# Splitting the first u chunk inside routing, in the buffers that held routing's weights, in a one-core diffusion block with retrieved experts

## The chip, the core and the metric

The kernel runs on one core of a Trainium2 chip. Its time is the device time of that core in microseconds (us). A core has TensorE (matmuls, "PE"; its weight loads "PEld"), VectorE ("DVE"), ScalarE ("ACT"), GpSimd ("POOL") and SyncE ("SP"), which here only issues DMA transfers. The engines run their own instruction streams and meet through semaphores.

## What is computed

One transformer-like layer over 1024 latent tokens of width 1024 (and 256 context tokens): token mixing by neighbourhood attention and a recurrence, then channel mixing by retrieval from 128 x 128 experts. The change touches the second half:

```python
def peer(h, w_q, keys, u, v):
    q = (h @ w_q).reshape(B, S, PEER_HEADS, 2, PEER_HALF)
    s = jnp.einsum('bshpd,hpkd->bshpk', q, keys)
    top_s, top_i = lax.top_k(s, PEER_TOPK)
    ...
    best_s, pos = lax.top_k(cand_s, PEER_TOPK)
    expert = jnp.take_along_axis(cand_i, pos, axis=-1)
    gate = jax.nn.softmax(best_s, axis=-1)
    ...
        act = jax.nn.gelu(jnp.einsum('td,thkd->thk', hc, u[ec]))
        return jnp.einsum('thk,thkd->td', gc * act, v[ec])
```

For each of 8 heads a token takes its 16 best out of 2 x 128 keys, then the 16 best of their sums; that names 128 experts per token, each a row of u (dotted with the token, then gelu) and a row of v (summed with the gates).

## The kernel before, in words

A float32 product is made of three matmuls (`product3`, lines 82 to 86): each operand is split into a high part, rounded by a copy on ScalarE, and a low part, the rest, which VectorE subtracts. So a weight chunk that has landed needs one ScalarE and one VectorE instruction before TensorE can use it.

The stages follow one another, each a block of instruction streams with a barrier of all engines behind it. Three of them matter here.

*Routing* (`project_and_route`) makes the queries with 16 weight chunks ("units" u = 0 to 15, after 8 chunks of another projection) and selects the 16 best keys of each half. Weights go through two buffers each, `raw`, `w_hi`, `w_lo`, that belong to a pool freed behind routing. Per unit VectorE splits the low part of the weight two units ahead (`low`, line 1368) and then selects (`top16`, lines 1214 to 1225, then a cast, line 1411). SyncE loads the weights in order, stores two token tiles (`tok_scr`), waits for all selections, and stores the lists (`best_scr`, `place_scr`, lines 1311 and 1312). The barrier follows.

*The u stage* (`activate_and_select`) computes act = gelu(tokens x u) for 6 of 8 token tiles densely, in 128 chunks c of 128 experts: SyncE loads a chunk of u (512 KB), ScalarE makes `u_hi` (`high`), VectorE `u_lo` (`low`, line 1706), TensorE runs 48 matmuls of 384 columns, ScalarE evicts. A chunk's high split waits until TensorE is done with the chunk three before (three places, `RING`), its low split follows two chunks ahead of TensorE. Between these, VectorE finishes the selection of the token tiles, part by part, in an order fixed by `selection_plan`, and uses the rows that GpSimd gathers by indirect DMA (line 1643, six places) for the two tiles that are not dense.

*The last stage* (`combine`) multiplies act by the gates and by v, chunk by chunk. For two tiles GpSimd issues, per expert, one look-up (line 1990) and one fetch of a row of v (line 1997); a fetch waits until the row R places before has been used (line 2038, VectorE), with R = 8.

Of the kernel before, what the change touches and what calls it, by code (L numbers as in the profile page):

```python
# [26 lines left out]
F32 = mybir.dt.float32  # L27
F32R = mybir.dt.float32r
BF16 = mybir.dt.bfloat16
U32 = mybir.dt.uint32  # L30
ALU = mybir.AluOpType
# [3 lines left out]
P = 128  # L35
D = 1024
KD = D // P
# [1190 lines left out]
def project_and_route(nc, io, keep):  # L1228
# [6 lines left out]
    with ExitStack() as ctx:  # L1235
# [44 lines left out]
        def weight(n):  # L1280
            return io["w_out"][n] if n < KD else io["w_pq"][n - KD]

        @block.sync
        def _(sp):
# [18 lines left out]
            sp.dma_start(keys, io["keys"].rearrange("p (u n) -> p u n", u=UNITS)).then_inc(keys_in, 16)  # L1303
            for n in range(KD + LOADED + 2, WEIGHTS):
                load(n)
# [12 lines left out]
        def _(act):  # L1318
# [32 lines left out]
            for u in range(UNITS):  # L1351
                for c, (c0, c1) in enumerate(split_columns(T)):
                    act.wait_ge(half_done, 2 * u + c + 1)
                    if u >= 2:
                        act.wait_ge(s_ready, u - 1)
                    nc.scalar.activation(q[:, u % 2, c0:c1], acc[:, u % 2, c0:c1], ACT.Copy).then_inc(q_done, 1)
                    if u == 1 and c == 0:
                        token_rows(1)
                if u + 2 < UNITS:
                    high(KD + u + 2)  # L1360
                if u == 0:
                    token_rows(0)

        @block.vector
        def _(dve):
# [37 lines left out]
            for u in range(UNITS):  # L1403
                if u + 2 < UNITS:
                    low(KD + u + 2)
                hold(dve, s_ready, u + 1, passed)
                s = score[:, u % 2].rearrange("p (t n) -> p t n", t=TT)
# [125 lines left out]
def activate_and_select(nc, io, keep):  # L1533
# [12 lines left out]
    with ExitStack() as ctx:  # L1546
        m = Pool(nc, ctx, "s")
        u_raw = m.sb("u_raw", [P, 2, KD, P])
        u_hi = m.sb("u_hi", [P, RING, KD, P], F32R)
        u_lo = m.sb("u_lo", [P, RING, KD, P], F32R)  # L1550
        a = m.sb("a", [P, 2, TD])
# [36 lines left out]
        block = ctx.enter_context(nc.Block())  # L1588

        @block.sync  # L1590
        def _(sp):
            def u_load(c):
                if c >= 2:
                    sp.wait_ge(u_lo_done, c - 1)
                sp.dma_start(u_raw[:, c % 2], io["u"][c].rearrange("p (k n) -> p k n", k=KD)).then_inc(u_in[c % 2], 16)
# [7 lines left out]
            def gates_out(b):  # L1603
                sp.wait_ge(g_copied, PER_BLOCK * (b + 1))
                sp.dma_start(io["gm_scr"][b], gm[:, b % 2]).then_inc(g_stored[b % 2], 16)

            sp.dma_start(iota[:], io["iota"]).then_inc(consts_in, 16)
            sp.dma_start(ident[:], io["ident"]).then_inc(consts_in, 16)
            sp.dma_start(lane[:], io["lane"]).then_inc(consts_in, 16)
            chosen_load(0)  # L1610
            u_load(0)
            u_load(1)
            for g in range(GATHERED):
                sp.dma_start(tok[:, g], io["tok_scr"][g]).then_inc(tok_in, 16)
            u_load(2)
            u_load(3)
# [30 lines left out]
        def _(act):  # L1647
            def high(c):
                act.wait_ge(u_in[c % 2], 16 * (c // 2 + 1))
                if c >= RING:  # L1650
                    act.wait_ge(a_ready, c - RING + 1)
                nc.scalar.activation(u_hi[:, c % RING], u_raw[:, c % 2], ACT.Copy).then_inc(u_hi_done, 1)

# [22 lines left out]
            def activated(g):  # L1676
                act.wait_ge(used, SEL * (g + 1))
                nc.scalar.activation(dots[:, g], dots[:, g], ACT.Gelu_apprx_tanh).then_inc(dots_gelu, 1)

            act.wait_ge(consts_in, 48)  # L1680
            for c in range(AHEAD):
                high(c)
            for c in range(NK):
# [19 lines left out]
        def _(dve):  # L1703
            def low(c):
                dve.wait_ge(u_hi_done, c + 1)
                nc.vector.tensor_tensor(u_lo[:, c % RING], u_raw[:, c % 2], u_hi[:, c % RING].bitcast(F32), ALU.subtract).then_inc(u_lo_done, 1)  # L1706

# [135 lines left out]
            nc.vector.memset(keep.y[:], 0.0).then_inc(y_zero, 1)  # L1843
            for c in range(AHEAD):
                low(c)
# [20 lines left out]
        def _(pe):  # L1866
            def quarter(c, q):
                s, n = c % 2, c % RING
                if q == 0:
                    pe.wait_ge(u_lo_done, c + 1)  # L1870
                    if c >= 2:
                        pe.wait_ge(act_done, c - 1)
                for k in range(q * (KD // 4), (q + 1) * (KD // 4)):
                    for h in range(2):
                        cols = slice(h * W, (h + 1) * W)
                        last = product3(nc, ps_a[:, s, h, 0:W], u_hi[:, n, k], u_lo[:, n, k], keep.dense_hi[:, k, cols], keep.dense_lo[:, k, cols],
                                        k == 0, k == KD - 1)
                if q == 3:
                    last.then_inc(a_ready, 1)
# [9 lines left out]

            def selected(d):  # L1890
                pe.wait_ge(step, BEFORE[DENSE_CHOICES[d] + 1])
                if d >= 1:
# [4 lines left out]

            pe.wait_ge(consts_in, 48)
            for c in range(NK):
# [10 lines left out]
def combine(nc, io, keep):  # L1910


    RING = 4
    R = 8
    BANKS = 2 * BOTH
# [8 lines left out]
    with ExitStack() as ctx:  # L1924
# [7 lines left out]
        ident = m.sb("ident", [P, P])  # L1932
        row = m.sb("row", [P, R, D])
        looked = m.sb("looked", [P, LOOKED, SEL])
# [11 lines left out]
            "consts_in", "used", "w_done", "y_zero", "y_left", "y_right", "turned"))  # L1946
        block = ctx.enter_context(nc.Block())
        row_chunks = NK - FIRST
        units_upto = [0 if c < FIRST else UNITS * (c - FIRST + 1) // row_chunks for c in range(NK)]
# [35 lines left out]
        def _(gp):  # L1985
# [7 lines left out]
            def fetch(n):  # L1993
                t, k = n % LOOKED, n // LOOKED
                if n >= R:
                    gp.wait_ge(used, n - R + 1)
                gp.indirect_dma_start(out=row[:, n % R], out_offset=None, in_=io["v_rows"],  # L1997
                                      in_offset=bass.IndirectOffsetOnAxis(ap=keep.expert[:, GATHERED + t, k:k + 1], axis=0)).then_inc(row_in[n % R], 16)
# [23 lines left out]
        def _(dve):  # L2022
# [5 lines left out]
            def unit(n):  # L2028
# [7 lines left out]
                else:  # L2036
                    dve.wait_ge(used, n - LOOKED + 1)
                nc.vector.scalar_tensor_tensor(out=y[:, t], in0=row[:, n % R], scalar=w[:, t, k:k + 1], in1=y[:, t],  # L2038
                                               op0=ALU.mult, op1=ALU.add).then_inc(used, 1)
# [67 lines left out]
def build(nc, io):  # L2107
    with ExitStack() as ctx:
# [21 lines left out]
        keep.dense_hi = b.sb("dense_hi", [P, KD, TD], F32R)  # L2130
        keep.dense_lo = b.sb("dense_lo", [P, KD, TD], F32R)
        with ExitStack() as routed:
            r = Pool(nc, routed, "routed")
            keep.gathered_hi = r.sb("gathered_hi", [P, KD, TG], F32R)
            keep.gathered_lo = r.sb("gathered_lo", [P, KD, TG], F32R)
            with ExitStack() as merged:
                g = Pool(nc, merged, "merged")
                keep.mg_hi, keep.mg_lo = (g.sb(x, [P, KD, T], F32R) for x in ("mg_hi", "mg_lo"))
                keep.raw = g.sb("raw", [P, 2, KD, P])
                keep.w_hi, keep.w_lo = (g.sb(x, [P, 2, KD, P], F32R) for x in ("w_hi", "w_lo"))  # L2140
                merge(nc, io, keep)
# [98 lines left out]
```

## Time and profile before

| | |
|---|---|
| time, median of 3 runs | 3629.02 us (3623.06 to 3631.27) |
| time of the profiled execution | 3625.86 us |
| its span, first to last instruction | 3624.1 us |
| TensorE busy in the span | 3279.6 us (90%) |
| VectorE busy | 2471.8 us (68%) |
| GpSimd busy | 1350.5 us (37%) |
| mean granted clock of TensorE | 0.953 of 2.4 GHz |

The stages can be told apart by the names in the rows: `p_` belongs to routing, `s_` to the u stage, `c_` to the last one, `back_` and `merged_` to buffers that outlive a stage. A granted clock of 0.50 is 1.2 GHz, 1.00 is 2.4 GHz. Times of rows are us from the start of the span, and busy times of engines overlap.

### The profile page before, as it was taken

How to read it: one execution, taken by the hardware profiler on the slowest of the kernel's cores; microseconds unless marked ns; L12 is line 12 of the kernel's file. 1: busy time of each engine (PE TensorE's matmuls, PEld its weight loads, DVE VectorE, ACT ScalarE, POOL GpSimd, SP SyncE). 2: the span in 40 equal slices, each digit the busy share in tenths (PEclk: the TensorE clock that was granted, in tenths of full speed). 3: DMA queues.
4: the chain of work that ended last, by engine and by line, in shares of the span. 5: the costliest groups of instructions: out<-in, count | busy, mean ns of one | idle time of the engine just before them, and what ended most of it. 6: DMA issues, size and time to landing. Idle time of an engine off the chain costs nothing. (4 is left out here: it accounts for less than half of the span.)

```text
span 3624.1 us, 47830 instructions
## 1 busy us (share of the span) xinstructions
PE 3279.6 (90%) x18306; PEld 2875.8 (79%) x18306; DVE 2471.8 (68%) x4437; ACT 1414.7 (39%) x2526; POOL 1350.5 (37%) x1028
## 2 busy tenths in 40 slices
PE   5899999799589899699999999999996989888888
PEld 2677777688478789699999999999995767676777
DVE  5134344378643478688878878888885777677778
ACT  3134344277521321146655555556541222222222
POOL 0000000000000000034656566555556888888884
PEclk8999999899789999899999999999998999999999
DMA  7411210111133311268999899999999999999997
GB/s 282 156 62 45 74 59 30 51 47 56 64 129 113 128 36 48 89 227 294 359 365 365 325 383 392 329 362 376 329 334 340 362 324 320 317 328 318 327 314 289
DMA packets 314883, 828.71 MB, mean 229 GB/s; under 512 B 35104, under 2 KB 115360, under 8 KB 309152
## 3 DMA queue, kind: packets, MB, share of 16 engines
q1 hardware_dynamic: 195872, 422.82, 32.9%
q0 software_dynamic: 118784, 402.85, 30.3%
q8 instruction: 145, 2.38, 0.3%
q14 instruction: 82, 0.67, 0.1%
HBM read 712.82 MB, written 112.72 MB: 228 GB/s over the span
## 5 line engine op out<-in xcount | busy, mean ns | idle before, releaser
L1643 POOL DMA_INDIRECT s_row<-in_u_rows,back_expert x256 | 352.4, 1377 | 1818.6 <-DVE back_expert L1816 1555.5
L84 PE MATMUL s_ps_a<-back_dense_hi,s_u_hi 128*128 128x384 f32 x2048 | 701.1, 342 | 39.3 <-DVE s_u_lo L1706 39.3
L86 PE MATMUL s_ps_a<-back_dense_hi,s_u_lo 128*128 128x384 f32 x2048 | 690.3, 337 | 0.0
L85 PE MATMUL s_ps_a<-back_dense_lo,s_u_hi 128*128 128x384 f32 x2048 | 689.7, 337 | 0.0
L84 PE MATMUL c_ps_y<-back_dense_hi 128*128 128x512 f32 x1024 | 416.5, 407 | 114.6 <-DVE back_dense_lo L2063 83.9
L2038 DVE SCALAR_TENSOR_TENSOR c_y<-c_row,c_w,c_y 128x1024 f32<-128x1024 f32 x256 | 328.5, 1283 | 192.6 <-DMA c_row<-in_v,back_expert 179.3
L1643 POOL DMA_INDIRECT s_row<-in_v,back_expert x256 | 335.9, 1312 | 249.1 <-DVE back_y L1840 195.4
L84 PEld LDWEIGHTS s_ps_a<-back_dense_hi,s_u_hi 128*128 128x128 f32 x2048 | 389.3, 190 | 40.1 <-issue 34.1
L85 PE MATMUL c_ps_y<-back_dense_lo,back_dense_hi 128*128 128x512 f32 x1024 | 411.0, 401 | 0.0
L86 PE MATMUL c_ps_y<-back_dense_hi,back_dense_lo 128*128 128x512 f32 x1024 | 410.0, 400 | 0.0
L85 PEld LDWEIGHTS s_ps_a<-back_dense_lo,s_u_hi 128*128 128x128 f32 x2048 | 389.1, 190 | 0.0
L86 PEld LDWEIGHTS s_ps_a<-back_dense_hi,s_u_lo 128*128 128x128 f32 x2048 | 388.2, 190 | 0.0
L1840 DVE SCALAR_TENSOR_TENSOR back_y<-s_row,s_w,back_y 128x1024 f32<-128x1024 f32 x256 | 320.6, 1283 | 80.9 <-DMA s_row<-in_v,back_expert 71.7
L1997 POOL DMA_INDIRECT c_row<-in_v,back_expert x256 | 339.1, 1325 | 79.1 <-issue 76.2
L1829 DVE SCALAR_TENSOR_TENSOR s_row<-s_row,s_tok 128x1024 f32<-128x1024 f32 x256 | 306.5, 1222 | 88.7 <-DMA s_row<-in_u_rows,back_expert 79.8
L1990 POOL DMA_INDIRECT c_looked<-act_scratch,back_place x256 | 322.9, 1261 | 88.4 <-issue 77.7
L84 PEld LDWEIGHTS c_ps_y<-back_dense_hi 128*128 128x128 f32 x1024 | 199.6, 195 | 177.8 <-issue 109.7
L2016 ACT ACTIVATE back_dense_hi<-c_a 128x512 fp32r<-128x512 f32 x128 | 81.0, 633 | 610.2 <-DVE c_a L2055 488.0
L1696 ACT ACTIVATE s_a<-s_ps_a 128x768 f32<-128x768 f32 x128 | 104.2, 814 | 450.3 <-PE s_ps_a L86 401.3
L86 PEld LDWEIGHTS c_ps_y<-back_dense_hi,back_dense_lo 128*128 128x128 f32 x1024 | 199.6, 195 | 43.8
L85 PEld LDWEIGHTS c_ps_y<-back_dense_lo,back_dense_hi 128*128 128x128 f32 x1024 | 199.9, 195 | 40.9
L1666 ACT ACTIVATE s_one<-s_apart,s_sel_t,s_neg_t 128x128 f32<-128x128 f32 x512 | 210.3, 485 | 19.3 <-PE s_ps_g L1887 17.6
(331 smaller groups left out, 6496.5 us busy)
## 6 DMA issues: line engine op xcount, KB each, us to landing
s_u_raw<-in_u SPq DMA_DIRECT2D x128, 512.0 KB
c_v_raw<-in_v SPq DMA_DIRECT2D x128, 512.0 KB
act_scratch<-s_a SPq DMA_DIRECT2D x128, 384.0 KB
gm_scratch<-s_gm SPq DMA_DIRECT2D x16, 2048.0 KB
c_a<-act_scratch SPq DMA_DIRECT2D x128, 256.0 KB
c_g<-gm_scratch SPq DMA_DIRECT2D x32, 1024.0 KB
a_w<-in_w_ada SPq DMA_DIRECT2D x24, 1024.0 KB, 7.8
gate_scratch<-at_gate SPq DMA_DIRECT2D x32, 256.0 KB, 2.0
```

The costliest lines, as they stand in the source:

```text
L84: nc.tensor.matmul(out, w_hi, x_hi, start=first, stop=False)
L85: nc.tensor.matmul(out, w_hi, x_lo, start=False, stop=False)
L86: return nc.tensor.matmul(out, w_lo, x_hi, start=False, stop=last)
L1643: gp.indirect_dma_start(out=row[:, n % R], out_offset=None, in_=table, in_offset=bass.IndirectOffsetOnAxis(ap=keep.expert[:, g, k:k + 1], ...
L1666: nc.scalar.activation(one1[:, g % 2, i], apart[:, g % 2, i], ACT.Relu, scale=neg_t[:, b, 2, t:t + 1], bias=sel_t[:, b, 2, t:t + 1]).then_ ...
L1696: nc.scalar.activation(a[:, c % 2].rearrange("p (h t) -> p h t", h=2), ps_a[:, c % 2, :, 0:W], ACT.Gelu_apprx_tanh).then_inc(act_done, 1)
L1829: nc.vector.scalar_tensor_tensor(out=row[:, n % R], in0=row[:, n % R], scalar=1.0, in1=tok[:, g], op0=ALU.mult, op1=ALU.mult, accum_out=do ...
L1840: nc.vector.scalar_tensor_tensor(out=keep.y[:, g], in0=row[:, n % R], scalar=w[:, g, k:k + 1], in1=keep.y[:, g], op0=ALU.mult, op1=ALU.add ...
L1990: gp.indirect_dma_start(out=looked[:, t, k:k + 1], out_offset=None, in_=table, in_offset=bass.IndirectOffsetOnAxis(ap=keep.place[:, t, k:k ...
L1997: gp.indirect_dma_start(out=row[:, n % R], out_offset=None, in_=io["v_rows"], in_offset=bass.IndirectOffsetOnAxis(ap=keep.expert[:, GATHER ...
L2016: nc.scalar.activation(wa_hi[:, s], a[:, s], ACT.Copy).then_inc(wa_hi_done, 1)
L2038: nc.vector.scalar_tensor_tensor(out=y[:, t], in0=row[:, n % R], scalar=w[:, t, k:k + 1], in1=y[:, t], op0=ALU.mult, op1=ALU.add).then_inc ...
```

## The change

The buffers `raw`, `w_hi` and `w_lo` move into the pool that lasts to the end. In routing, the SyncE queue loads u chunks 0 and 1 behind the last weights, ScalarE makes the high part of chunk 0 behind unit 14, VectorE its low part ahead of the selection of unit 15, and ScalarE waits at the end of the block for chunk 1's landing. The u stage uses these buffers for two of its three places (a new pair, `third_hi` and `third_lo`, is the third), starts TensorE on chunk 0 without a wait, splits from chunk 1 on, issues the first lists and chunk 2 ahead of the constants, and TensorE waits for the constants only ahead of the transposes (`selected`). The last stage has seven row places, two of them in `raw` and five of its own. The core of the diff:

```diff
@@ project_and_route
-            return io["w_out"][n] if n < KD else io["w_pq"][n - KD]
+            return io["w_out"][n] if n < KD else io["w_pq"][n - KD] if n < WEIGHTS else io["u"][n - WEIGHTS]
...
-            for n in range(KD + LOADED + 2, WEIGHTS):
+            for n in range(KD + LOADED + 2, WEIGHTS + 2):
                 load(n)
...
-                if u + 2 < UNITS:
+                if u + 2 <= UNITS:
                     high(KD + u + 2)
...
+            act.wait_ge(raw_in[(WEIGHTS + 1) % 2], 16 * ((WEIGHTS + 1 - LOADED) // 2 + 1))
...
                 if u + 2 < UNITS:
                     low(KD + u + 2)
+                if u == UNITS - 1:
+                    low(WEIGHTS)
@@ activate_and_select
+        def u_hi(c):
+            return keep.w_hi[:, c % RING] if c % RING < 2 else third_hi[:]
...
             def u_load(c):
-                if c >= 2:
-                    sp.wait_ge(u_lo_done, c - 1)
+                if c >= 3:
+                    sp.wait_ge(u_lo_done, c - 2)
...
+            chosen_load(0)
+            u_load(2)
             sp.dma_start(iota[:], io["iota"]).then_inc(consts_in, 16)
             sp.dma_start(ident[:], io["ident"]).then_inc(consts_in, 16)
             sp.dma_start(lane[:], io["lane"]).then_inc(consts_in, 16)
-            chosen_load(0)
-            u_load(0)
-            u_load(1)
             for g in range(GATHERED):
                 sp.dma_start(tok[:, g], io["tok_scr"][g]).then_inc(tok_in, 16)
-            u_load(2)
             u_load(3)
...
+            for c in range(1, AHEAD):
+                high(c)
             act.wait_ge(consts_in, 48)
-            for c in range(AHEAD):
-                high(c)
...
                 if q == 0:
-                    pe.wait_ge(u_lo_done, c + 1)
+                    if c >= 1:
+                        pe.wait_ge(u_lo_done, c)
...
             def selected(d):
+                pe.wait_ge(consts_in, 48)
...
-            pe.wait_ge(consts_in, 48)
             for c in range(NK):
@@ combine
-    R = 8
+    R = 7
...
+        def row(n):
+            return own[:, n % R - 2] if n % R >= 2 else keep.raw[:, n % R].rearrange("p k n -> p (k n)")
@@ build
+        keep.raw = b.sb("raw", [P, 2, KD, P])
+        keep.w_hi, keep.w_lo = (b.sb(x, [P, 2, KD, P], F32R) for x in ("w_hi", "w_lo"))
```

Three places show how the instructions stand. On SyncE in routing, behind the loads of the query weights (`in_w_pq`; `merged_raw` before, `back_raw` now, is `raw`):

```order
 L1303 DMA p_sums<-in_keys 128x2048
-L1288 DMA merged_raw<-in_w_pq 128x1024 x12
+L1288 DMA back_raw<-in_w_pq 128x1024 x12
+L1288 DMA back_raw<-in_u 128x1024 x2
 L1308 DMA tok_scratch<-p_x 128x1024 x2
 L1311 DMA best_scratch<-p_x 128x256
```

Two loads of u now stand between the last weight and the token stores. On SyncE behind the barrier, before:

```order
L1607 DMA s_iota<-in_iota 128x128
L1608 DMA s_ident<-in_ident 128x128
L1609 DMA s_lane<-in_lane 128x2
L1600 DMA s_chosen_best<-best_scratch 128x256
L1601 DMA s_chosen_place<-place_scratch 128x256
L1595 DMA s_u_raw<-in_u 128x1024 x2
L1614 DMA s_tok<-tok_scratch 128x1024 x2
L1595 DMA s_u_raw<-in_u 128x1024 x3
L1624 DMA act_scratch<-s_a 128x768
```

The same place on SyncE now:

```order
L1608 DMA s_chosen_best<-best_scratch 128x256
L1609 DMA s_chosen_place<-place_scratch 128x256
L1603 DMA back_raw<-in_u 128x1024
L1617 DMA s_iota<-in_iota 128x128
L1618 DMA s_ident<-in_ident 128x128
L1619 DMA s_lane<-in_lane 128x2
L1621 DMA s_tok<-tok_scratch 128x1024 x2
L1603 DMA back_raw<-in_u 128x1024 x2
```

Chunks 0 and 1 are gone from here, and the lists and chunk 2 are the first issues. On VectorE at the end of routing, before: the last instructions of unit 14, then unit 15, the jump out of the barrier, and the u stage's first instructions:

```order
L1411 CAST p_x<-p_place 128x8x16
L1214 MAX p_x<-p_score 128x8 x8
L1217 MATCH_REPLACE p_x<-p_x,p_score 128x128 x8
L1219 MAX_INDEX p_place<-p_x,p_score 128x8 x8
L1222 MAX p_x<-p_x 128x8 x8
L1225 MAX_INDEX p_place<-p_x 128x8 x8
L1411 CAST p_x<-p_place 128x8x16
L1235 UNCONDITIONAL_BRANCH
L1702 UNCONDITIONAL_BRANCH
L1843 MEMSET back_y 128x2048
L1706 TENSOR_TENSOR s_u_lo<-s_u_raw,s_u_hi 128x1024 x3
```

The same stretch of VectorE now:

```order
L1414 CAST p_x<-p_place 128x8x16
L1369 TENSOR_TENSOR back_w_lo<-back_raw,back_w_hi 128x1024
L1214 MAX p_x<-p_score 128x8 x8
L1217 MATCH_REPLACE p_x<-p_x,p_score 128x128 x8
L1219 MAX_INDEX p_place<-p_x,p_score 128x8 x8
L1222 MAX p_x<-p_x 128x8 x8
L1225 MAX_INDEX p_place<-p_x 128x8 x8
L1414 CAST p_x<-p_place 128x8x16
L1235 UNCONDITIONAL_BRANCH
L1709 UNCONDITIONAL_BRANCH
L1850 MEMSET back_y 128x2048
L1713 TENSOR_TENSOR back_w_lo<-back_raw,back_w_hi 128x1024
L1713 TENSOR_TENSOR s_third_lo<-back_raw,s_third_hi 128x1024
```

One low split (`back_w_lo`, chunk 0 of u) has moved from behind the jump to the front of unit 15's selection.

## Rows read from the trace of the kernel before

**Rows 1.** Busy time by stage: stretch, length, busy us per engine, clock, DMA share, GB/s.

```profile
1513.00:2755.00 1242.00, 1202.59 (x7180) 1197.11 (x7180) 1043.77 (x1692) 662.49 (x1434) 687.22 (x511) 0.98 0.91 338
...
2779.00:3609.00 830.00, 741.94 (x3072) 594.28 (x3072) 626.10 (x704) 202.75 (x258) 652.78 (x503) 0.96 0.93 325
```

**Rows 2.** Timeline of TensorE at three places: start, duration, instruction, idle before it.

```profile
1477.55 2.01 PE L1458 MATMUL p_score<-p_sums,p_x 128*128 128x128 f32 x16
1513.49 0.66 PE L84 MATMUL s_ps_a<-back_dense_hi,s_u_hi 128*128 128x384 f32 x1 [33.93 <-DVE s_u_lo L1706]
...
2779.11 0.76 PE L84 MATMUL c_ps_y<-back_dense_hi 128*128 128x512 f32 x1 [26.68 <-DVE back_dense_lo L2057]
```

**Rows 3.** Timeline of VectorE around the barrier behind routing.

```profile
1482.68 1.68 DVE L1214 MAX8 p_x<-p_score 128x8 f32<-128x128 f32 x8 [0.26 <-DVE p_x L1411]
...
1503.98 1.76 DVE L1843 MEMSET back_y<- 128x2048 f32 x1 [10.97 <-PEq L1490]
1512.12 2.43 DVE L1706 TENSOR_TENSOR s_u_lo<-s_u_raw,s_u_hi 128x1024 fp32r<-128x1024 f32 x2 [6.37 <-ACT s_u_hi L1652]
1517.85 1.22 DVE L1706 TENSOR_TENSOR s_u_lo<-s_u_raw,s_u_hi 128x1024 fp32r<-128x1024 f32 x1 [3.30 <-ACT s_u_hi L1652]
1518.99 1.15 DVE L1758 TENSOR_TENSOR s_cand<-s_chosen_best 128x512 f32<-128x512 f32 x2
...
1526.09 1.22 DVE L1706 TENSOR_TENSOR s_u_lo<-s_u_raw,s_u_hi 128x1024 fp32r<-128x1024 f32 x1 [2.09 <-ACT s_u_hi L1652]
```

**Rows 4.** Timeline of SyncE behind that barrier: DMA issues.

```profile
1503.48 0.33 SPq L1607 DMA_DIRECT2D s_iota<-in_iota  x1
...
1505.75 0.91 SPq L1595 DMA_DIRECT2D s_u_raw<-in_u  x2
```

**Rows 5.** Timeline of ScalarE: the split of u chunk 0.

```profile
1511.03 1.06 ACT L1652 ACTIVATE s_u_hi<-s_u_raw 128x1024 fp32r<-128x1024 f32 x1 [32.68 <-DMA s_u_raw<-in_u]
```

**Rows 6.** Stretches of the first two u chunks and of the last stage's start.

```profile
1513.40:1524.20 10.80, 10.71 (x49) 10.74 (x50) 7.00 (x28) 2.34 (x2) 0.00 (x0) 0.78 0.48 156
1524.20:1532.50 8.30, 8.30 (x50) 8.30 (x49) 6.26 (x39) 1.76 (x2) 0.00 (x0) 1.00 0.31 111
2779.10:2784.20 5.10, 5.09 (x12) 4.03 (x13) 4.58 (x6) 2.21 (x3) 4.19 (x4) 0.50 1.09 345
```

**Rows 7.** DMA issues of two transfers: count, KB each, median us from issue to landing.

```profile
s_tok<-tok_scratch SPq DMA_DIRECT2D x2, 512.0 KB, 6.9
...
s_iota<-in_iota SPq DMA_DIRECT2D x1, 64.0 KB, 1.7
```

**Rows 8.** Waits in the u stage: us in total, times, longest.

```profile
POOL s_row L1643 <- DVE s_row L1829: 216.5, 95, 26.1
...
PE s_ps_a L84 <- DVE s_u_lo L1706: 39.3, 3, 33.9
```

**Rows 9.** Waits from 1500 to 1600 us.

```profile
POOL s_row L1643 <- DVE s_row L1829: 27.9, 3, 26.1
DVE s_u_lo L1706 <- ACT s_u_hi L1652: 15.5, 5, 6.4
```

**Rows 10.** Timeline at the end of the u stage, TensorE and VectorE.

```profile
2752.08 0.34 PE L86 MATMUL s_ps_a<-back_dense_hi,s_u_lo 128*128 128x384 f32 x1
...
2760.38 3.79 DVE L1840 SCALAR_TENSOR_TENSOR back_y<-s_row,s_w,back_y 128x1024 f32<-128x1024 f32 x3 [0.77 <-DMA s_row<-in_v,back_expert]
```

**Rows 11.** Lines 1997 (fetches) and 2038 (their use): duration, first and last start, idle time.

```profile
L1997 POOL DMA_INDIRECT c_row<-in_v,back_expert x256: 937/1427/2642, 2789.4 to 3584.7; - x128
...
  issue: 76.2, 250
  DVE c_y L2038: 2.9, 6
...
L2038 DVE SCALAR_TENSOR_TENSOR c_y<-c_row,c_w,c_y x256: 1270/1284/1331, 2796.3 to 3600.8; 128x1024 f32<-128x1024 f32 x128
```

**Rows 12.** Timeline of GpSimd near its last fetches.

```profile
3579.96 1.14 POOL L1997 DMA_INDIRECT c_row<-in_v,back_expert  x1 [0.66 <-DVE c_y L2038]
```

More of the change, by code:

```diff
@@ L1547, in activate_and_select @@
         m = Pool(nc, ctx, "s")
-        u_raw = m.sb("u_raw", [P, 2, KD, P])
-        u_hi = m.sb("u_hi", [P, RING, KD, P], F32R)
-        u_lo = m.sb("u_lo", [P, RING, KD, P], F32R)
+        u_raw = keep.raw
+        third_hi, third_lo = (m.sb(x, [P, KD, P], F32R) for x in ("third_hi", "third_lo"))
         a = m.sb("a", [P, 2, TD])
@@ L1588, in activate_and_select, with u_lo @@
         block = ctx.enter_context(nc.Block())
+        def u_hi(c):
+            return keep.w_hi[:, c % RING] if c % RING < 2 else third_hi[:]
+        def u_lo(c):
+            return keep.w_lo[:, c % RING] if c % RING < 2 else third_lo[:]
         @block.sync
@@ L1648, in high @@
             def high(c):
-                act.wait_ge(u_in[c % 2], 16 * (c // 2 + 1))
+                if c >= 2:
+                    act.wait_ge(u_in[c % 2], 16 * (c // 2))
                 if c >= RING:
                     act.wait_ge(a_ready, c - RING + 1)
-                nc.scalar.activation(u_hi[:, c % RING], u_raw[:, c % 2], ACT.Copy).then_inc(u_hi_done, 1)
+                nc.scalar.activation(u_hi(c), u_raw[:, c % 2], ACT.Copy).then_inc(u_hi_done, 1)
             def gated_rows(g):
@@ L1704, in low @@
             def low(c):
-                dve.wait_ge(u_hi_done, c + 1)
-                nc.vector.tensor_tensor(u_lo[:, c % RING], u_raw[:, c % 2], u_hi[:, c % RING].bitcast(F32), ALU.subtract).then_inc(u_lo_done, 1)
+                dve.wait_ge(u_hi_done, c)
+                nc.vector.tensor_tensor(u_lo(c), u_raw[:, c % 2], u_hi(c).bitcast(F32), ALU.subtract).then_inc(u_lo_done, 1)
             def turned_in(d):
@@ L1843, in _ @@
             nc.vector.memset(keep.y[:], 0.0).then_inc(y_zero, 1)
-            for c in range(AHEAD):
+            for c in range(1, AHEAD):
                 low(c)
@@ L1867, in quarter @@
             def quarter(c, q):
-                s, n = c % 2, c % RING
+                s = c % 2
                 if q == 0:
-                    pe.wait_ge(u_lo_done, c + 1)
+                    if c >= 1:
+                        pe.wait_ge(u_lo_done, c)
                     if c >= 2:
@@ L1875, in quarter @@
                         cols = slice(h * W, (h + 1) * W)
-                        last = product3(nc, ps_a[:, s, h, 0:W], u_hi[:, n, k], u_lo[:, n, k], keep.dense_hi[:, k, cols], keep.dense_lo[:, k, cols],
+                        last = product3(nc, ps_a[:, s, h, 0:W], u_hi(c)[:, k], u_lo(c)[:, k], keep.dense_hi[:, k, cols], keep.dense_lo[:, k, cols],
                                         k == 0, k == KD - 1)
@@ L1932, in combine @@
         ident = m.sb("ident", [P, P])
-        row = m.sb("row", [P, R, D])
+        own = m.sb("own", [P, R - 2, D])
         looked = m.sb("looked", [P, LOOKED, SEL])
@@ L1996, in fetch @@
                     gp.wait_ge(used, n - R + 1)
-                gp.indirect_dma_start(out=row[:, n % R], out_offset=None, in_=io["v_rows"],
+                gp.indirect_dma_start(out=row(n), out_offset=None, in_=io["v_rows"],
                                       in_offset=bass.IndirectOffsetOnAxis(ap=keep.expert[:, GATHERED + t, k:k + 1], axis=0)).then_inc(row_in[n % R], 16)
@@ L2037, in unit @@
                     dve.wait_ge(used, n - LOOKED + 1)
-                nc.vector.scalar_tensor_tensor(out=y[:, t], in0=row[:, n % R], scalar=w[:, t, k:k + 1], in1=y[:, t],
+                nc.vector.scalar_tensor_tensor(out=y[:, t], in0=row(n), scalar=w[:, t, k:k + 1], in1=y[:, t],
                                                op0=ALU.mult, op1=ALU.add).then_inc(used, 1)
@@ L2138, in build @@
                 keep.mg_hi, keep.mg_lo = (g.sb(x, [P, KD, T], F32R) for x in ("mg_hi", "mg_lo"))
-                keep.raw = g.sb("raw", [P, 2, KD, P])
-                keep.w_hi, keep.w_lo = (g.sb(x, [P, 2, KD, P], F32R) for x in ("w_hi", "w_lo"))
                 merge(nc, io, keep)
```

## The prediction

> **What bounds the kernel now.** I read the busy time by stage first [rows 1], then the last instructions of routing and the first of the next stage on each engine [rows 2 to 5], then the waits inside that stage and its end [rows 8 to 10], and last the final stage's gathers [rows 11, 12].
>
> From 1513 to 2755 us, the stage over the 128 chunks of u ("the u stage"), TensorE is busy 1202.6 of 1242 us at a granted clock of 0.98 [rows 1]: TensorE paces it, 8.3 us a chunk at full clock [rows 6]. Ahead of it stands a gap. Routing's last matmuls begin at 1477.55 and last 2.01 us; the u stage's first begins at 1513.49, after 33.93 us of idleness that a split on VectorE ended [rows 2]. What fills it, in order: VectorE selects the last routing unit, from 1482.68 [rows 3]; SyncE stores the selected lists; all engines meet in a barrier; SyncE's first issue behind it comes at 1503.48, and five issues later, at 1505.75, u chunk 0 [rows 4]; ScalarE splits off its high part at 1511.03 [rows 5], VectorE its low part at 1512.12 [rows 3]; TensorE starts. Of the 33.9 us, 23.9 lie ahead of SyncE's 1503.48 and 10.0 behind it. Only the 10.0 are within the change's reach.
>
> **The change, part by part.**
>
> *Chunk 0 split in routing.* Two loads of u join routing's SyncE queue. They wait for the low splits of routing's last two weights, which stand ahead of the selections of units 12 and 13, so they land long before the barrier. Behind them the two token stores are issued later; nothing reads them before the barrier, and the list stores behind wait for unit 15's selection anyway. ScalarE's added high split (1.06 us [rows 5]) follows its copies of unit 14, well ahead of the low one. VectorE's added low split stands ahead of the selection of unit 15, and there VectorE is on the path: it idles 0.26 us only, for its own result [rows 3]. The nearest price is the distance from such a split's start to the next instruction's, 1517.85 to 1518.99 = 1.14 us [rows 3]; bounds 0.9 (it covers the 0.26) and 1.22 (its duration). I take 1.14: lists, barrier and SyncE's first issue move from 1503.48 to 1504.62.
>
> *TensorE's start behind the barrier.* Chunk 0 then needs nothing more, and the wait for the constants has moved to the transposes, the first of them in the ninth chunk. What remains is the way from the barrier to the first instruction, which no row shows for a TensorE that has its data. Nearest rows: VectorE's clearing of y at 1503.98, 0.50 us behind SyncE's first issue [rows 3, 4]. I take 0.5; bounds 0 (SyncE's own) and 2.2 (0.5 and the shortest landing in the list of transfers, 1.7 us for a constant [rows 7], should the engine still have to fetch something). TensorE starts at 1504.62 + 0.5 = 1505.1. **Gain: 1513.5 - 1505.1 = 8.4 us**; bounds 6.6 (1.22 and 2.2) and 9.1 (0.9 and 0).
>
> *The clock at the start.* Chunk 0 takes 10.8 us at a granted clock of 0.78, the next 8.3 at 1.00 [rows 6]: the first matmuls run at 1.2 GHz. The gap is now 25.6 us instead of 33.9. Behind the 26.68 us gap ahead of the last stage [rows 2] the clock is 0.50 as well [rows 6]. So the start is as slow as before: no term.
>
> *Chunk 1* keeps both splits behind the barrier: ScalarE to 1506.2, then VectorE, after its clearing (1.76 us [rows 3]), to 1508.1. TensorE wants it at 1505.1 + 10.8 = 1515.9. Hidden; the cover is 8 us.
>
> *Chunk 2 and the first selection.* SyncE now issues two lists, chunk 2, three constants and two token tiles, some 0.47 us apart [rows 4]; the second token tile goes out at 1507.9. It takes 6.9 us [rows 7], with one u chunk ahead of it instead of two: in by 1514.8. VectorE waits there, with chunk 2's low split and the first selection queued behind. That block ran from 1517.85 to 1524.0 (1526.09 less 2.09 idle) [rows 3], and now runs from 1514.8 to 1521.0. TensorE wants chunk 2 at 1524: hidden by 8 us. Chunk 3's split could start at 1526.1 - 8.4 = 1517.7, so VectorE is 3.3 us late against a pure shift. It gets that back: of the 15.5 us that it waited for ScalarE in the first 100 us [rows 9], 6.37, 3.30 and 2.09 are the first three waits [rows 3], and 3.7 us follow in two later ones. The gathers that wait for this selection have 26.1 us to spare: so long GpSimd, its first places filled, waits for VectorE to use one [rows 9].
>
> *Inside the u stage* the instructions are the same, with other buffers. Chunk 3's load waits for chunk 1's low split instead of chunk 0's, which is over at 1508.1, ahead of its turn. TensorE's waits for a split add up to 39.3 us, 33.9 of them the gap [rows 8]; 5.4 are left. A TensorE that starts 8.4 us earlier ends 8.4 us earlier.
>
> *Its end.* TensorE's last matmul starts at 2752.08, VectorE's last gathered rows end at 2764.2 [rows 10]. VectorE's low split of a chunk waits for ScalarE's high split, and that until TensorE is done with the chunk three before; so VectorE is held to TensorE's pace, and the tail of 12 us moves as a whole. (A rival says otherwise.)
>
> *Seven row places instead of eight.* In the last stage GpSimd bounds: 652.8 us busy of 830 [rows 1], and 0.30 us (76.2 / 250) before nearly every issue [rows 11], with two issues to a row. It waits for a free place only 6 times, 2.9 us in all [rows 11], one of them at 3579.96 [rows 12]. I set each of the 256 fetches (first 2789.4, last 3584.7) against the end of the use seven rows before (first use 2796.3, last 3600.8) [rows 11]: with seven places fetches 250 to 255 would start up to 3.3 us later; up to fetch 244 the tightest has 8.5 us to spare. The last row is used 16 us after its fetch, against 7.5 on average over all, so 3.3 us less is still early. Nothing; bounds 0 and 3.3.
>
> **The sum.** Against the profiled execution, 3625.86 us: 3625.9 - 8.4 = 3617.5. The median of the three runs, 3629.02, lies 3.2 us above that execution. The mean of the four times is 3627.3; less 8.4 it is 3618.9, and I say 3619.
>
> **Rivals.**
>
> *The gathers set the u stage's end and give part of it back.* For: VectorE's rows end 12 us after TensorE [rows 10], and the DMA engines are 0.91 busy throughout [rows 1]. If bytes decide, the stage gains only the two u chunks that left it: 1.05 MB at 338 GB/s [rows 1] = 3.1 us, and the time is 3627.3 - 3.1 = 3624. Against: GpSimd waited 216.5 us in this stage for VectorE to use a row of the first half [rows 8], so gathers were mostly ready to go and held back by the pace.
>
> *TensorE's first instructions are late.* Before, 10 us lay between barrier and first matmul and hid whatever an engine needs to get its first instructions behind the jump out of the barrier; now that is bare. With the 1.7 us above, TensorE starts at 1506.8, the gain is 6.7 and the time 3620.6. Against: VectorE takes the same jump and needs 0.50 us [rows 3, 4]. The Trainium skill, "Runtime: NRT & Kernel Launch", section Instruction fetch mechanics, says that a taken branch to a page outside the small window of fetched instructions stalls the engine until a DMA has brought that page; VectorE's row speaks against such a stall here, but it is another engine.
>
> *Slower: GpSimd meets its seventh place.* If rows took longer from fetch to use than seven fetches take (7 x 3.1 = 22 us, [rows 11]: 795 us for 255), each fetch would start 0.66 us behind the use that frees its place [rows 12] instead of 0.30 us behind the issue before, on the engine that bounds the stage: 0.36 us each. From 23 such fetches the gain is gone, from 43 it is slower by 0.2%; all 249 would cost 90 us: 3709. Against: none of the first 245 comes within 8.5 us.
>
> **How the numbers follow.** 0.2%, about what a measurement of this kernel can tell from no change, is 7.3 us. Forecast 0.72, gathers 0.14, late instructions 0.08, seventh place 0.04, a larger gain 0.02. The forecast's 8.4 lies close to that bound, and three runs of one kernel spread over 8.2 us, so a median moves by two or three: of its 0.72 I count 0.55 as faster, 0.17 as the same. Late instructions: 0.04 and 0.04. Gathers: the same, but for 0.01 slower. Faster 0.55 + 0.04 + 0.02 = 0.61; the same 0.17 + 0.04 + 0.13 = 0.34; slower 0.05. Range: the lowest run less the largest gain, 3623.1 - 9.1 = 3614, to the highest less the least, 3631.3 - 6.6 = 3625, widened for half of the gathers' case: 3613.5 to 3627.
>
> **What would show it.** Right: a gap of 25.6 us on TensorE; its first matmul 0.5 us behind SyncE's first issue, which is 1.1 us later; no wait for chunks 1 to 3; the u stage as long as before from its first matmul to VectorE's last row (2764.2 - 1513.5 = 1250.7 us); GpSimd waiting for places only among its last fetches. Wrong: TensorE over 1 us behind SyncE, a wait for a split in the first four chunks, a u stage longer by some of what was gained, or waits for places in the middle of the last stage.

## The result, and the profile after

| | before | after |
|---|---|---|
| time, median of 20 runs each | 3626.71 us (3616.89 to 3642.02) | 3613.85 us (3602.32 to 3630.30) |
| ratio, 95% interval | | 0.9963 [0.9950, 0.9976] |
| profiled execution, its span | 3625.86, 3624.1 us | 3607.25, 3605.5 us |

The changed kernel is faster by 13.4 us (0.0037 x 3626.7; 8.7 to 18.1). It was timed twice more beside its experiments: 0.9970 [0.9952, 0.9988] and 0.9979 [0.9963, 0.9994], that is 10.9 and 7.6 us. The three, each weighted by the inverse square of its interval's half width, give 0.9970 [0.9961, 0.9978]: **11.0 us [7.8, 14.1]**. I forecast 8.4. The interval of the three holds it, that of the first comparison just does not.

The boundary behind routing, after. First the timeline of SyncE, behind the barrier; it answers to [rows 4]:

```profile
1508.27 0.32 SPq L1608 DMA_DIRECT2D s_chosen_best<-best_scratch  x1
...
1511.01 0.91 SPq L1621 DMA_DIRECT2D s_tok<-tok_scratch  x2
```

TensorE's timeline (it answers to [rows 2, 10]): the first matmul of the u stage, the first transposes of a selection in its ninth chunk, the last matmul.

```profile
1508.31 0.66 PE L84 MATMUL s_ps_a<-back_dense_hi,back_w_hi 128*128 128x384 f32 x1 [25.05 <-PEq L1493]
...
1583.31 0.79 PE L1904 MATMUL s_ps_t<-s_ident,s_sel 128*128 128x128 f32 x3 [2.45 <-DVE s_sel L1820]
...
2736.74 0.34 PE L86 MATMUL s_ps_a<-back_dense_hi,back_w_lo 128*128 128x384 f32 x1
```

The gap is 25.05 us instead of 33.93, and what ended it is the barrier (PEq, line 1493), no longer a split. VectorE's timeline, for [rows 3, 10]:

```profile
1486.30 1.22 DVE L1369 TENSOR_TENSOR back_w_lo<-back_raw,back_w_hi 128x1024 fp32r<-128x1024 f32 x1
1487.44 1.67 DVE L1214 MAX8 p_x<-p_score 128x8 f32<-128x128 f32 x8
...
1508.77 1.76 DVE L1850 MEMSET back_y<- 128x2048 f32 x1 [11.02 <-PEq L1493]
1510.45 1.16 DVE L1713 TENSOR_TENSOR back_w_lo<-back_raw,back_w_hi 128x1024 fp32r<-128x1024 f32 x1
...
1517.90 1.23 DVE L1713 TENSOR_TENSOR s_third_lo<-back_raw,s_third_hi 128x1024 fp32r<-128x1024 f32 x1 [6.29 <-DMA s_tok<-tok_scratch]
1519.05 1.15 DVE L1765 TENSOR_TENSOR s_cand<-s_chosen_best 128x512 f32<-128x512 f32 x2
...
1523.96 1.22 DVE L1713 TENSOR_TENSOR back_w_lo<-back_raw,back_w_hi 128x1024 fp32r<-128x1024 f32 x1
...
1538.56 1.22 DVE L1713 TENSOR_TENSOR s_third_lo<-back_raw,s_third_hi 128x1024 fp32r<-128x1024 f32 x1 [0.17 <-ACT s_third_hi L1659]
...
2743.86 6.45 DVE L1847 SCALAR_TENSOR_TENSOR back_y<-s_row,s_w,back_y 128x1024 f32<-128x1024 f32 x5 [1.52 <-DMA s_row<-in_v,back_expert]
```

The added low split of chunk 0 costs 1487.44 - 1486.30 = 1.14 us there. Behind the barrier VectorE waits for the second token tile, with chunk 2's split queued behind; but from chunk 3's split on it waits for ScalarE hardly at all.

Busy time of the first two chunks, of the u stage and of the last stage (columns as in [rows 1]), against [rows 1, 6]:

```profile
1508.30:1518.50 10.20, 10.19 (x50) 10.20 (x51) 3.44 (x3) 3.40 (x4) 0.00 (x0) 0.83 0.78 246
1518.50:1526.80 8.30, 8.30 (x50) 8.30 (x49) 8.01 (x42) 1.76 (x2) 0.00 (x0) 1.00 0.40 125
...
1508.00:2739.00 1231.00, 1198.42 (x7180) 1192.93 (x7180) 1042.65 (x1690) 663.64 (x1434) 689.45 (x509) 0.99 0.92 341
2757.00:3590.00 833.00, 739.49 (x3070) 591.35 (x3071) 628.88 (x707) 204.45 (x259) 650.82 (x509) 0.96 0.93 327
```

Chunk 0 again begins below full clock, but takes 10.20 us at 0.83 instead of 10.80 at 0.78. The waits from 1503 to 2756 us (against [rows 8]), then the last stage's fetches, line 2009, with what ended GpSimd's idle time before them (against [rows 11]):

```profile
POOL s_row L1649 <- DVE s_row L1836: 206.2, 90, 26.1
```

```profile
L2009 POOL DMA_INDIRECT c_own<-in_v,back_expert x182: 933/1262/2642, 2780.2 to 3566.7; - x182
L2009 POOL DMA_INDIRECT back_raw<-in_v,back_expert x74: 937/1142/2644, 2775.2 to 3561.7; - x74
...
  issue: 76.1, 246
  DVE c_y L2050: 7.1, 10
```

GpSimd's waits for gathered rows to be used are 206 us as against 216, with the same longest one. In the last stage it waits for a place 10 times instead of 6, 7.1 us instead of 2.9: seven places are just enough.

**What a single trace cannot tell.** In this profile the u stage is also 10 us shorter from its first to its last matmul (1228.4 against 1238.6 us), and the last stage 3.8 us shorter from its first matmul to the end of the span (841.2 against 845.0 us). Both are within the scatter: in two further profiles of the same changed kernel the first of these lengths is 1234.4 and 1238.2 us, and in profiles of kernels that begin the stage about as late as before, or later, it runs from 1229.3 to 1256.8 (table below); the second runs from 834.3 to 850.6 us in the twelve profiles with seven row places. I therefore compare positions near the boundary and times of many runs. In the changed kernel these positions repeat within 0.1 us.

Where chunk 0 is loaded behind the barrier, they do not. The experiment e2_rows7 below has the kernel before's program up to the end of the u stage, and there TensorE's gap is 1.2 us shorter:

```profile
1514.16 0.66 PE L84 MATMUL s_ps_a<-back_dense_hi,s_u_hi 128*128 128x384 f32 x1 [32.71 <-DVE s_u_lo L1706]
```

In e3_place, with the same order of loads, it is 32.71 us as well. From the issue of chunk 0's load to ScalarE's split 5.28 us passed in the trace of before [rows 4, 5], but 4.00 us in e2 (1507.70 to 1511.70). So the 33.93 us from which the forecast set out is the longest of three readings.

### The profile page after: what moved, and what is told of

The parts are those of the page before. It is cut to its first block and busy times, and to the rows that moved or that the text cites. A ratio compares the mean times of both kernels' runs of the same rounds, so it can differ in the third digit from the quotient of the medians.

```text
span 3605.5 us, 47832 instructions
## 1 busy us (share of the span) xinstructions
PE 3276.7 (91%) x18306; PEld 2870.0 (80%) x18306; DVE 2472.4 (69%) x4437; ACT 1415.4 (39%) x2526; POOL 1346.6 (37%) x1028
## 5 line engine op out<-in xcount | busy, mean ns | idle before, releaser
L84 PE MATMUL s_ps_a<-back_dense_hi,back_w_hi 128*128 128x384 f32 x1376 | 469.8, 341 | 29.5 <-PEq L1493 25.0
L86 PE MATMUL s_ps_a<-back_dense_hi,back_w_lo 128*128 128x384 f32 x1376 | 462.8, 336 | 0.0
L85 PE MATMUL s_ps_a<-back_dense_lo,back_w_hi 128*128 128x384 f32 x1376 | 462.4, 336 | 0.0
L2050 DVE SCALAR_TENSOR_TENSOR c_y<-c_own,c_w,c_y 128x1024 f32<-128x1024 f32 x182 | 233.7, 1284 | 134.9 <-DMA c_own<-in_v,back_expert 131.9
L84 PEld LDWEIGHTS s_ps_a<-back_dense_hi,back_w_hi 128*128 128x128 f32 x1376 | 260.8, 190 | 30.2 <-issue 25.2
L85 PEld LDWEIGHTS s_ps_a<-back_dense_lo,back_w_hi 128*128 128x128 f32 x1376 | 260.7, 189 | 0.0
L86 PEld LDWEIGHTS s_ps_a<-back_dense_hi,back_w_lo 128*128 128x128 f32 x1376 | 260.1, 189 | 0.0
L2009 POOL DMA_INDIRECT c_own<-in_v,back_expert x182 | 232.9, 1280 | 58.8 <-issue 54.2
L84 PE MATMUL s_ps_a<-back_dense_hi,s_third_hi 128*128 128x384 f32 x672 | 230.1, 342 | 0.0
```

The source lines that it names most:

```text
L84: nc.tensor.matmul(out, w_hi, x_hi, start=first, stop=False)
L85: nc.tensor.matmul(out, w_hi, x_lo, start=False, stop=False)
L86: return nc.tensor.matmul(out, w_lo, x_hi, start=False, stop=last)
L2009: gp.indirect_dma_start(out=row(n), out_offset=None, in_=io["v_rows"], in_offset=bass.IndirectOffsetOnAxis(ap=keep.expert[:, GATHERED + t, ...
L2050: nc.vector.scalar_tensor_tensor(out=y[:, t], in0=row(n), scalar=w[:, t, k:k + 1], in1=y[:, t], op0=ALU.mult, op1=ALU.add).then_inc(used, 1)
```

## The experiments

Theory A: the whole gain is TensorE's earlier start of the u stage, one us for one us. Rivals: the gain comes from the buffers, the row places or the new order of the loads; gathers or VectorE end the stage and give part of the start back; or an earlier start brings more than its own length.

| kernel | TensorE idle before chunk 0, us | transposes minus SyncE's first issue | first to last u matmul | ratio to before |
|---|---|---|---|---|
| before | 33.93 | 85.5 | 1238.6 | 1 |
| changed | 25.05 | 75.0 | 1228.4 | 0.9963 [0.9950, 0.9976] |
| e5_again | 25.03 | 75.0 | 1234.4 | 0.9970 [0.9952, 0.9988] |
| e9_changed | 25.03 | 75.1 | 1238.2 | 0.9979 [0.9963, 0.9994] |
| e3_place | 32.71 | 84.2 | 1232.4 | 1.0010 [0.9995, 1.0024] |
| e2_rows7 | 32.71 | 84.7 | 1256.8 | 1.0001 [0.9980, 1.0021] |
| e1_held | 36.22 | 86.8 | 1243.8 | 1.0002 [0.9982, 1.0021] |
| e11_held | 35.09 | 86.2 | 1229.3 | 1.0018 [1.0003, 1.0034] |
| e6_held16 | 41.16 | 91.0 | 1240.4 | 1.0012 [0.9990, 1.0034] |

The third column is the start of the first transposes less SyncE's first issue behind the barrier, for instance 1583.31 - 1508.27.

**e1_held and e11_held: the change without its early start.**

```diff
-                    if c >= 1:
+                    if c == 0:
+                        pe.wait_ge(u_lo_done, 2)
+                    else:
                         pe.wait_ge(u_lo_done, c)
```

> The changed kernel, but TensorE waits ahead of chunk 0 until chunk 2 is split (in the changed kernel's trace that is over 10.8 us after the barrier; before, TensorE started 10.0 us after it). All else stays: the early loads, the split in routing, the buffers, seven row places. Theory A (all of the gain is TensorE's earlier start): the gap on TensorE is 36 us, two more than before, and the time is 1 to 2 us above the kernel before. Theory B (some 4 us of the 13 come from something else in the change): 2 to 4 us below it. If TensorE's start is worth nothing (the gathers set the stage's end): as fast as the changed kernel, 13 us below.

TensorE's timeline of this kernel, its first matmul of the u stage:

```profile
1522.74 0.69 PE L84 MATMUL s_ps_a<-back_dense_hi,back_w_hi 128*128 128x384 f32 x1 [36.22 <-DVE s_third_lo L1713]
```

The gain is gone: 1.0002 [0.9982, 1.0021]. All else of the change was still in it. This interval alone still holds Theory B's 2 to 4 us below (0.9989 to 0.9994); weighted as above with e11_held it is 1.0012 [1.0000, 1.0024], which does not.

> TensorE held at chunk 0 until chunk 2 is split, once more, beside the changed kernel on one chip. The traces put its gap at 36.5 us against 25.3 and its slow first matmuls 1.3 us longer at half speed. Theory A1: 11.2 + 0.6 = 11.9 us slower than the changed kernel. Theory A2 (more than one to one, 1.4 us for each): 17 us slower.

1.0018 [1.0003, 1.0034] beside 0.9979: 0.0039 x 3624 = 14 us, between the two numbers expected, and it does not tell them apart. The gap was 35.09 us this time, so by the traces it should have been 10.1 us and the longer slow start.

**e2_rows7 and e3_place: the other parts alone.** e2 is the kernel before with `R = 7`. e3 has the new buffers and seven places, but loads, splits and waits stand where they were before:

```diff
-                if u == UNITS - 1:
-                    low(WEIGHTS)
...
-            chosen_load(0)
-            u_load(2)
             sp.dma_start(iota[:], io["iota"]).then_inc(consts_in, 16)
...
+            chosen_load(0)
+            u_load(0)
+            u_load(1)
...
```

> The kernel before with seven row places in the last stage instead of eight, nothing else. My prediction: no difference; waits of GpSimd for a place only at its last 6 fetches or so, a few us in all. If fewer rows in flight help the last stage (it was 4.7 us shorter in the changed kernel's trace): 4 to 5 us faster. If GpSimd meets the seventh place: slower, 0.36 us for each such fetch.

1.0001 [0.9980, 1.0021]. GpSimd's waits for a place in its last stage, 2.9 us in 6 before, were:

```profile
POOL c_row L1997 <- DVE c_y L2038: 7.4, 12, 1.8
```

So seven places add 4.5 us of waits there, and no time that can be measured.

> The changed kernel's buffers (routing's weight buffers kept for u, a third pair of its own, rows in two of them, seven row places), but the loads, the splits and the waits of the kernel before: chunks 0 and 1 loaded and split behind the barrier. Theory A: as the kernel before, a gap of 34 us on TensorE. Theory B, if the further 4 us come from where the buffers lie: 4 us faster.

1.0010 [0.9995, 1.0024]: buffers and places without the early start bring nothing.

**e6_held16: how much is one us of start worth?** The changed kernel, with TensorE held longer:

```diff
+                    if c == 0:
+                        pe.wait_ge(top_done, 2 * PH)
+                    else:
```

> The changed kernel, but TensorE waits ahead of u chunk 0 for the first 16 operations of VectorE's first selection, which ended at 1524.0 us in the changed kernel's trace: TensorE's first matmul of the u stage at 1524.1 instead of 1508.3 us, 15.8 us later, and its first chunk 10.8 us instead of 10.2. Nothing else of the program differs. Theory A1 (one us at the start is one us at the end): 16 us slower than the changed kernel, 6 to 7 us slower than before, ratio to before 1.002. Theory A2 (more than one to one, 13.4 us for 9.5): 22 us slower than the changed kernel, ratio to before 1.0025 or more. If gathers or VectorE set the u stage's end: less than 10 us slower than the changed kernel, ratio to before 0.999 or less.

```profile
1523.79 0.69 PE L84 MATMUL s_ps_a<-back_dense_hi,back_w_hi 128*128 128x384 f32 x1 [41.16 <-DVE s_work L1775]
```

TensorE's timeline shows a gap 16.1 us longer than the changed kernel's. The time: 1.0012 [0.9990, 1.0034] beside 0.9970 in the same comparison, 0.0042 x 3625.5 = 15.2 us more; the medians differ by 18.0. One to one fits. A loss under 10 us, as the gathers' rival asks, would put the ratio at 0.9998 beside that 0.9970; the interval does reach there, so this run alone does not exclude it.

**e5_again and e9_changed: the size of the gain.** Nothing is edited.

> The changed kernel once more, unaltered, to narrow its gain. Theory A1 (the gain is TensorE's earlier start and nothing else, which one profile put at 8.9 us in the gap and 0.6 us in the first chunk): ratio 0.9974, 9.5 us, and the two measurements together stay compatible with it. Theory A2 (an earlier start brings more than its own length): 13 us again, ratio 0.9963.

> The changed kernel beside the next two on one chip. The two measurements so far give 0.9963 and 0.9970. Theory A1 (the 8.9 us of the gap and the 0.6 us of the first chunk, nothing else): 0.9974, and with the earlier ones a mean that stays within 0.996 to 0.998.

0.9970 and 0.9979. With the first result the mean is 11.0 us [7.8, 14.1], which holds both the 8.4 that I forecast and what the boundary shows: at the first transposes the changed kernel is 85.5 - 75.0 less the 1.2 us by which its barrier is later, that is 9.3 us, ahead of before, and 8.5 and 8.0 us ahead of e2 and e3. That an early start pays more than its length is not needed to explain this, but it is not excluded either: the interval holds 13 us too.

**e7_busy: does idleness make the slow start?**

```diff
             scores(UNITS - 1)
+            pe.wait_ge(q_done, 2 * UNITS)
+            for n in range(120):
+                nc.tensor.matmul(acc[:, 0, 0:TD // 2], w_hi[:, 0, n % KD], keep.dense_hi[:, n % KD, 0:TD // 2], start=True, stop=True)
```

> The changed kernel, and TensorE adds 120 matmuls, whose result nothing reads, behind routing's last scores, some 20 us of work inside the gap of 25 us that ends with the barrier; the barrier itself should not move. If the slow first matmuls of the u stage come from TensorE's idleness ahead of them: granted clock 1.00 in chunk 0, which takes 8.3 us instead of 10.2, and the u stage begins as before; 1.9 us less than the changed kernel, which is too little for the ratio and has to be read in the trace. If the clock falls at the barrier whatever stood ahead of it: chunk 0 stays at 10.2 us.

TensorE's timeline: the last of the added matmuls, then chunk 0.

```profile
1499.69 2.25 PE L1494 MATMUL p_acc<-back_dense_hi,back_w_hi 128*128 128x384 f32 x12
1506.15 0.66 PE L84 MATMUL s_ps_a<-back_dense_hi,back_w_hi 128*128 128x384 f32 x1 [4.22 <-PEq L1496]
1506.61 0.52 PE L85 MATMUL s_ps_a<-back_dense_lo,back_w_hi 128*128 128x384 f32 x1
```

Busy time of its added work, and of chunks 0 and 1:

```profile
1482.00:1501.50 19.50, 19.50 (x114) 19.50 (x114) 13.08 (x80) 0.00 (x0) 0.00 (x0) 1.00 0.20 69
1506.10:1516.20 10.10, 10.05 (x50) 10.08 (x51) 4.07 (x4) 3.41 (x4) 0.00 (x0) 0.84 0.75 248
1516.20:1524.50 8.30, 8.30 (x50) 8.30 (x49) 8.01 (x46) 1.75 (x2) 0.00 (x0) 1.00 0.49 149
```

At full clock until 1501.94, idle for 4.22 us only, and chunk 0 still takes 10.1 us at 0.84. So the long idleness is not what makes the start slow: the row behind 4.22 us reads like the one behind 25.05. Nor does a longer gap always make it slower: behind 41.16 us, in e6, chunk 0's first matmul is 9.9 us ahead of chunk 1's, in the changed kernel 10.0 and before 10.6. The ratio, 0.9974 [0.9956, 0.9993], is the changed kernel's.

**e4_early2, e10_early2 and e8_shift2: use the gap itself.** TensorE idles 25 us, so chunks 0 and 1 can be multiplied in routing, into PSUM that outlives it (chunk 1 split and chunk 2 loaded there too):

```diff
             scores(UNITS - 1)
+            for c in range(2):
+                pe.wait_ge(lo_done, WEIGHTS + c - LOADED + 1)
+                pe.wait_ge(q_done, 2 * (UNITS - 1 + c))
+                ...
...
-            for c in range(NK):
+            for c in range(2, NK):
                 for q in range(4):
                     quarter(c, q)
```

> Further in the same direction: TensorE multiplies chunks 0 and 1 inside routing, while VectorE selects unit 15 and SyncE stores the lists; chunk 1 is split and chunk 2 loaded there too; VectorE splits chunks 2 and 3 first behind the barrier. TensorE then starts chunk 2 some 3 us behind the barrier instead of 18.5. If TensorE paces the u stage: up to 15 us faster than the changed kernel. If VectorE (84% busy there) and the gathers pace it, TensorE only waits for splits later: 0 to 5 us faster than the changed kernel, and waits of TensorE for splits of 10 us or more appear in the stage.

The first comparison gave 0.9949 [0.9931, 0.9967], some 5 us under the changed kernel, and so it was repeated beside that kernel:

> Chunks 0 and 1 multiplied in routing, the plan of the u stage as in the changed kernel, once more, beside the changed kernel on one chip: 0.995 and some 5 to 6 us below the changed kernel, if the earlier 0.9949 was more than scatter; the same as the changed kernel, as the run with the shifted plan (0.9972) was, if not.

0.9984 [0.9972, 0.9996], and the changed kernel 0.9979. Weighted as above the two give 0.9973 [0.9963, 0.9983], the changed kernel's own 0.9970: **two chunks of TensorE's work taken off the u stage brought nothing that this measurement can tell from nothing.** The two readings lie 0.0035 apart, more than their intervals allow for, so this mean is less certain than its interval says; the 15 us of one us for one us (a ratio near 0.993) is in neither. The waits of TensorE between 1500 and 1660 us in e10:

```profile
PE s_ps_t L1910 <- DVE s_sel L1828: 11.6, 1, 11.6
PE held_acc L84 <- ACT s_a L1711: 4.2, 1, 4.2
PE held_acc L84 <- DVE back_w_lo L1721: 1.6, 1, 1.6
```

TensorE meets VectorE's first dense selection 11.6 us too early. Its timeline:

```profile
1577.92 0.87 PE L1910 MATMUL s_ps_t<-s_ident,s_sel 128*128 128x128 f32 x3 [11.59 <-DVE s_sel L1828]
```

That is 72.9 us behind SyncE's first issue (1504.99), where the changed kernel has 75.0: of 16.6 us of matmuls (2 x 8.3) 2.1 are left there. VectorE's share suggests why. Busy time of the 64 or 65 us up to these transposes, first of the kernel before, then of the changed one, then of e10; VectorE is the third engine:

```profile
1523.90:1589.00 65.10, 62.76 (x363) 62.44 (x361) 56.14 (x148) 19.84 (x22) 6.75 (x6) 1.00 0.44 158
```

```profile
1518.00:1583.10 65.10, 62.86 (x363) 62.54 (x361) 61.53 (x174) 19.85 (x22) 6.72 (x6) 1.00 0.46 166
```

```profile
1514.00:1577.90 63.90, 50.71 (x290) 49.82 (x289) 59.45 (x172) 17.97 (x19) 6.91 (x6) 0.94 0.48 162
```

VectorE is busy 86% of it before, 95% after the change (61.53 of 65.10), 93% in e10, whose VectorE still waits for lists and token tiles at its beginning: the change has nearly used up VectorE's slack there, and what TensorE gains beyond is waited away at these transposes. e8 puts VectorE's plan, the transposes and the gates two chunks later:

> The kernel that multiplies chunks 0 and 1 in routing, with the u stage's plan (the parts of VectorE's selections, the transposes, the gates, the gathered rows) put two chunks later, so that it stands to the time of the barrier as it does in the changed kernel. In the run without the shift TensorE waited 11.1 us for VectorE's first selection and three times 4.8 us for a split. If these waits took what two chunks in routing should have brought: they go, and the time is 22 to 25 us below before, ratio 0.993 to 0.994. If VectorE's work of the u stage itself is the bound once TensorE is two chunks ahead: no change against the run without the shift, ratio 0.995, and the waits turn up elsewhere. If the shifted plan makes VectorE's rows end later: ratio above 0.995.

(The three waits for a split in e4's trace are 4.8 us together, not each, so the waits were some 16 us and not 25.) TensorE's wait for the first dense selection fell to 3.5 us, and still the ratio was 0.9972 [0.9953, 0.9992]. Over the whole stage its waits ahead of transposes that no row explains are 17.0 us, against 3.4, 7.9 and 10.3 in the three profiles of the changed kernel and 12.5 in e10:

```profile
PE s_ps_t L1910 <- issue: 17.0, 3, 7.0
```

So taking the 11 us wait away does not bring the two chunks back either. What takes them in e8 stays open; it is one trace, and the scatter of the stage is as large. VectorE's share thus accounts for the wait at the first transposes; that it also takes the two chunks' time is not shown. No version here beats the changed kernel in more than one comparison.

## Why the forecast was right or wrong, step by step

The mechanism held: e1_held and e11_held take away TensorE's early start and with it the whole gain; e2 and e3, the other parts, give none. What failed is the size of the sum's one term, the gain of 8.4 us: in the first comparison it measured 13.4, above my upper bound of 9.1. The time came out at 3613.85 us against 3619, at the low end of the range; the ratio puts it at 0.9963 x 3626.71 = 3613.3, just below the range. Two steps inside the term are known to be wrong, TensorE's start and the clock, and both made it too small. A third, the 33.93 us of the gap before, 1.2 us above two other readings, made it too large, so that 8.4 lies within what the boundary shows (8.0 to 9.3) partly by luck. What the first comparison showed beyond that no step accounts for, and its cause stays open.

- **The added low split** on the path: 1.14 us forecast, 1.14 measured. From the start of unit 15's part on VectorE to SyncE's first issue it was 1503.48 - 1482.68 = 20.80 us [rows 3, 4], and is 1508.27 - 1486.30 = 21.97, so 1.17 us later.
- **TensorE's start behind the barrier** is a step that failed in size: 0.5 us forecast, from VectorE's row; measured 1508.31 - 1508.27 = 0.04. TensorE, with its data there, started with SyncE's first issue, while VectorE's first row is 0.50 us behind it, as before (1508.77): one engine's row was a poor price for the other. The gap became 25.05 us, not 25.6.
- **The clock at the start** failed too: "no term" was 0.6 us. That the start is still below full clock was right; that it is as slow as before was argued from gaps, and e6 and e7 show that the gap's length does not set it: 10.1 us after 4.2 us idle, 10.2 after 25.05, 10.8 after 33.9 [rows 2, 6], and after 41.16 as short as in the changed kernel. What does set it stays open.
- **The sum** by this one pair of traces is 33.93 - 25.05 + 0.6 = 9.5 us, not 8.4, and even my upper bound, 9.1, left it out, since it had nothing for the clock. At the first transposes 9.3 of it are kept. Against e2 and e3, where the gap is 32.71, it is 8.5 and 8.0 there: the 33.93 was one reading, and I gave it no range. Of the 5.2 us between forecast and median these terms are 1.1 at most and the base 0.6 (I took 3627.3, measured 3626.71); some 3.4 no step accounts for, which is of the size of the scatter: the gain was 13.4 us in the first comparison and is 11.0 over three.
- **Chunks 1 to 3** hidden: no wait for a split on TensorE in the first 100 us but for the barrier, and the one 2.4 us wait for a selection, which the kernel before has as well (2.36 us).
- **VectorE 3.3 us late, and gets it back**: its block with chunk 2's split began 1517.90 - 1508.27 = 9.6 us behind SyncE's first issue (forecast 10.2), chunk 3's split came at 15.7 instead of 16.4, and by 1538.56 it was waiting for ScalarE again, 0.17 us. It got it back, but with nothing over; that this slack was being spent I did not price, and e4 and e10 met it.
- **The u stage as long as before**: 1250.7 us forecast, 2750.31 - 1508.31 = 1242.0 in the first profile. Other profiles of the same kernel say that this is scatter (first to last matmul 1228.4, 1234.4, 1238.2); I had no spread of that length to set the range by. VectorE's last rows end 13.2 us behind TensorE (2750.31 - 2737.08), 11.8 before [rows 10]: the tail moved with it.
- **Seven places**: nothing in time, as forecast. That waits come only among the last fetches was not quite so: three short ones, 0.9 us in all, lie between 3000 and 3300 us.
- **Rivals.** Gathers that set the end: against it, the time's 11.0 us [7.8, 14.1] excludes the 3.1 us that this rival leaves, and e1 and e11 lose the gain with the start; e6 loses what its start loses, as well as the intervals tell. TensorE's first instructions late: 0.04 us. The Trainium skill, "Runtime: NRT & Kernel Launch", section Instruction fetch mechanics, has a taken branch to a page outside the window of fetched instructions stall an engine until that page is fetched. For the jump out of this barrier TensorE's row shows no such stall; whether its target lay outside the window no row shows. The seventh place on GpSimd's path: not borne out, with 10 waits of 7.1 us in all, where 23 were needed to undo the gain, and no loss of time in e2.

## What to carry to other kernels

Look at every stage boundary for the engine that paces the next stage, and give it its first operands ahead of the barrier: what it gains is at most the distance from SyncE's first issue behind the barrier to its first instruction there (10.0 us in the trace of before), and the price is what the preparation adds to the engine that the barrier waits for. Before going further along that way, read the busy share of the helping engine in the first stretch behind the boundary, not over the stage: here it stood at 95%, and of the next 16.6 us that TensorE had ready only 2.1 were left at its first wait for that engine. And take the spread from several profiles before reading a difference out of two: of a stage's length, where 10 us meant nothing here, and also of a load's landing, which varied by 1.3 us.

## What I had not expected of the hardware

- TensorE's first matmul came 0.04 us behind SyncE's first issue, VectorE's first instruction 0.50 us.
- 20 us of matmuls at a granted clock of 1.00 ahead of the barrier and 4.22 us of idleness: the first chunk ran at 0.84, much as it did after 25 us of idleness (0.83).
- A stage of 1240 us, whose instructions on TensorE are the same, varied by 28 us from first to last matmul among nine profiles (1228.4 to 1256.8), with 0.90 to 0.92 of the DMA engines' time in use.
